# Gain products of the second token half and of the context on VectorE, and GLA tiles turned one product earlier

## The diff under test

VectorE instead of GpSimd makes the gain products of the context tiles in front of MLA, of the second half of the x tiles in front of MLA (with the product with the last norm's row), and of the second half of all tiles in front of GLA. The turns of the two context tiles in front of MLA stand one product later in the MLP's order. The banks of the turns in front of MLA are listed tile by tile, and the rotation of the banks from the latents on starts at bank 4 instead of 0. VectorE's split of x tile 0 stands ahead of its scaling of x tile 3. In front of GLA, TensorE turns tile t before the product of tile t - 1 instead of behind it.

```diff
--- before.py
+++ after.py
@@ -964,11 +964,16 @@
         q.wait_ge(S.norm_row_load, ("mod", i))
         q.e.tensor_tensor(gain[:, :], gain[:, :], self.mod_spare[i][:, :], ALU.mult).then_inc(*S.mod_gain_row.of((i, c)))
 
-    def pool_mod_tile(self, q, i, t, half):
+    def made_gained(self, i, t, half):
+
+        by_dve = half == 1 or i == 0 and t >= XT
+        return self.S.dve if by_dve else self.S.gained
+
+    def gained_tile(self, q, i, t, half):
         S, sl = self.S, slice(512 * half, 512 * half + 512)
         q.wait_ge(S.mod_gain_row, (i, "all"))
         q.e.tensor_tensor(self.mod_z[i][t][:, sl], self.second_tiles()[t][:, sl], self.mod_gain[i][self.cond_of(t)][:, sl],
-                          ALU.mult).then_inc(*S.gained.of((("mod", i), t, half)))
+                          ALU.mult).then_inc(*self.made_gained(i, t, half).of((("mod", i), t, half)))
 
     def act_mod_square(self, q, src, junk, total, key):
 
@@ -1000,7 +1005,7 @@
         q.wait_ge(S.norm_row_load, ("mod", i))
         for half in range(2):
             sl = slice(512 * half, 512 * half + 512)
-            q.wait_ge(S.gained, (st, t, half))
+            q.wait_ge(self.made_gained(i, t, half), (st, t, half))
             q.e.scalar_tensor_tensor(z[:, sl], z[:, sl], r, self.mod_shift[i][c][:, sl], ALU.mult, ALU.add).then_inc(*S.mod_scaled.of((st, t, half)))
 
     def mod_place(self, t, half):
@@ -1926,8 +1931,8 @@
                         self.pe_modulation(q, l, 4 * (c - 1) + 2 * g + n // XT)
                     if l + 1 < DEPTH and c == 4 and g and end and t >= 2:
                         self.pe_tile_norm(q, self.after_mlp(l), t - 2)
-                    if l + 1 == DEPTH and c == 4 and 8 * g + n in (7, 8):
-                        self.pe_mod_tile(q, 0, 8 * g + n - 3)
+                    if l + 1 == DEPTH and c == 4 and 8 * g + n in (8, 9):
+                        self.pe_mod_tile(q, 0, XT + 8 * g + n - 8)
 
     def pe_widening_start(self, q, l):
 
@@ -2109,10 +2114,9 @@
 
 
     def mod_banks(self, i, t):
-        if i == 0 and t >= XT:
-            return (0, 1)
-        used = self.bank["l0"] if i == 0 else self.bank["v"][0]
-        return [b for b in range(8) if b not in used]
+        if i == 0:
+            return ((2, 3), (0, 1), (2, 3), (0, 1), (0, 1), (2, 3))[t]
+        return [b for b in range(8) if b not in self.bank["v"][0]]
 
     def between_sum(self, t, half):
         return self.tiny[:, 18 + 2 * t + half:19 + 2 * t + half]
@@ -2135,24 +2139,16 @@
         q.wait_ge(S.mod_gain_row, (0, 0))
         gain = self.mod_gain[0][0]
         q.e.tensor_tensor(gain[:, :], gain[:, :], self.norm_row[:, :], ALU.mult).then_inc(*S.mod_gain_row.of((0, "all")))
-        q.wait_ge(S.context_load, 0)
-        for t in range(XT, T):
-            for half in range(2):
-                self.pool_mod_tile(q, 0, t, half)
-        for half in range(2):
-            for t in range(XT):
-                sl = slice(512 * half, 512 * half + 512)
-                q.wait_ge(S.added, (l, 3, half, t))
-
-                q.wait_ge(S.normed, (st, XT + min(t, 1), 1))
-                q.wait_ge(S.mod_product, (l, 11))
-                if half:
-                    q.e.tensor_tensor(self.xg[:, t, :], self.x[:, t, sl], self.norm_row[:, sl], ALU.mult).then_inc(*S.gained.of(("between", t, 1)))
-                self.pool_mod_tile(q, 0, t, half)
-                if half == 0:
-                    q.wait_ge(S.gained, (st, t, 0))
-                    q.wait_ge(S.square, ("between", t, 0))
-                    q.e.tensor_tensor(self.x[:, t, sl], self.x[:, t, sl], self.norm_row[:, sl], ALU.mult).then_inc(*S.gained.of(("between", t, 0)))
+        for t in range(XT):
+            sl = slice(0, 512)
+            q.wait_ge(S.added, (l, 3, 0, t))
+
+            q.wait_ge(S.normed, (st, XT + min(t, 1), 1))
+            q.wait_ge(S.mod_product, (l, 11))
+            self.gained_tile(q, 0, t, 0)
+            q.wait_ge(S.gained, (st, t, 0))
+            q.wait_ge(S.square, ("between", t, 0))
+            q.e.tensor_tensor(self.x[:, t, sl], self.x[:, t, sl], self.norm_row[:, sl], ALU.mult).then_inc(*S.gained.of(("between", t, 0)))
 
     def act_between_square(self, q, t, half):
         sl = slice(512 * half, 512 * half + 512)
@@ -2161,7 +2157,7 @@
 
     def act_gained_square(self, q, t, half):
         sl = slice(512 * half, 512 * half + 512)
-        q.wait_ge(self.S.gained, ("between", t, half))
+        q.wait_ge(self.S.dve if half else self.S.gained, ("between", t, half))
         self.act_mod_square(q, self.between_gained(t, half), self.mlp_junk[:, sl], self.mod_sum(t, half), (("mod", 0), t, half))
 
     def act_between_root(self, q, t):
@@ -2181,8 +2177,8 @@
         if n == 6:
             for t in range(XT, T):
                 self.act_mod_root(q, 0, t)
-        if n in (7, 8):
-            self.act_mod_upper(q, 0, n - 3)
+        if n in (8, 9):
+            self.act_mod_upper(q, 0, XT + n - 8)
         if 8 <= n < 12:
             self.act_between_square(q, n - 8, 0)
         if 10 <= n < 14:
@@ -2204,13 +2200,24 @@
         if n == 5:
             for t in range(XT, T):
                 self.dve_mod_mean(q, 0, t, True)
+        if n == 5:
+            q.wait_ge(S.context_load, 0)
+            for t in range(XT, T):
+                for half in range(2):
+                    self.gained_tile(q, 0, t, half)
         if n == 6:
             for t in range(XT, T):
                 self.dve_mod_tile(q, 0, t)
-        if n in (7, 8):
-            self.dve_mod_lower(q, 0, n - 3)
+        if n in (8, 9):
+            self.dve_mod_lower(q, 0, XT + n - 8)
         if n >= 12:
-            t = n - 12
+            t, sl = n - 12, slice(512, 1024)
+            q.wait_ge(S.added, (DEPTH - 1, 3, 1, t))
+            q.wait_ge(S.row_load, "between")
+            q.wait_ge(S.normed, (st, T - 1, 1))
+            q.wait_ge(S.mod_product, (DEPTH - 1, 11))
+            q.e.tensor_tensor(self.xg[:, t, :], self.x[:, t, sl], self.norm_row[:, sl], ALU.mult).then_inc(*S.dve.of(("between", t, 1)))
+            self.gained_tile(q, 0, t, 1)
             if t:
                 self.dve_mod_tile(q, 0, t - 1)
             e = self.between_scale(t)
@@ -2222,9 +2229,9 @@
             q.e.scalar_tensor_tensor(self.mod_scale(t), e, EPS, self.mod_sum(t, 0), ALU.mult, ALU.add).then_inc(*S.mean.of((st, t)))
 
     def dve_between_end(self, q):
+        self.dve_mod_lower(q, 0, 0)
         self.dve_mod_tile(q, 0, XT - 1)
-        for t in range(2):
-            self.dve_mod_lower(q, 0, t)
+        self.dve_mod_lower(q, 0, 1)
 
     def act_between_scale(self, q):
         S, r = self.S, self.tiny[:, 26:26 + XT]
@@ -2253,7 +2260,7 @@
 
     def plan_mla_banks(self):
 
-        turn, bank = Turn(range(8)), {}
+        turn, bank = Turn([4, 5, 6, 7, 0, 1, 2, 3]), {}
         bank["l0"], bank["l1"] = turn.take(T), turn.take(T)
         for g in range(4):
             bank["uq", g] = turn.take(T)
@@ -2727,10 +2734,9 @@
             self.pool_mod_gain(q, 1, c)
         S.mod_gain_row.also((1, "all"))
         self.pool_gate_weights(q)
-        for g in range(2):
-            for t in range(T):
-                q.wait_ge(S.added, ("mla", g, t))
-                self.pool_mod_tile(q, 1, t, g)
+        for t in range(T):
+            q.wait_ge(S.added, ("mla", 0, t))
+            self.gained_tile(q, 1, t, 0)
 
     def dve_mla_output(self, q):
         S = self.S
@@ -2746,11 +2752,12 @@
                     if t:
                         self.dve_mla_mean(q, t - 1)
                 if end and g:
-
                     if t == 0:
                         self.dve_mla_mean(q, T - 1)
                         self.dve_mla_gated(q, g, t)
                     self.dve_mla_add(q, g, t)
+                    q.wait_ge(S.added, ("mla", 1, t))
+                    self.gained_tile(q, 1, t, 1)
                     if t + 1 < T:
                         self.dve_mla_gated(q, g, t + 1)
                     if t >= 3:
@@ -2930,8 +2937,8 @@
                                  lambda t, g=g: [(S.gla_act, ("v", g, t))], need)
         if g == 0:
             for t in range(1, T):
+                self.pe_mod_tile(q, 1, t)
                 next(product)
-                self.pe_mod_tile(q, 1, t)
         run((product, 1))
 
     def act_gla_values(self, q, g):
```

## The computation

```python
# end of the first block
    h2 = rms_norm(x, norm_mlp_w)
    x = x + jnp.square(jax.nn.relu(h2 @ w_ff1)) @ w_ff2
...
    return rms_norm(x, final_norm_w)
# each layer i of the second block (i = 0: MLA, i = 1: GLA)
    sx, scx, gx = (m[:, None, :] for m in modulation(c, ada_w[i], ada_b[i]))
    sc, scc, gc = modulation(c_ctx, ada_w[i], ada_b[i])
    hx = rms_norm_2(x, norm_g[i]) * (1 + scx) + sx
    hc = rms_norm_2(ctx, norm_g[i]) * (1 + scc) + sc
    yc, yx = mixer(hc, hx, ...)          # begins with hc @ w_in and hx @ w_in
    x = x + gx * yx
    ctx = ctx + gc * yc                  # only after the MLA layer
```

## Baseline

| What | Value |
|---|---|
| time, median of three runs | 2546.89 us |
| span of the profiled execution | 2547.0 us |
| that execution's own time | 2548.75 us |
| busy: TensorE / VectorE / ScalarE / GpSimd | 2405.4 / 1266.7 / 1017.6 / 367.4 us |
| GpSimd gain products of x between the blocks (L970) | 8, mean 1487 ns |
| GpSimd products with the last norm's row, second half (L2150) | 4, mean 1288 ns |
| GpSimd gain products in front of GLA (L970) | 12, mean 1296 to 1304 ns |
| a VectorE product or sum of 128x512 in SBUF (L2774) | 0.69 us |
| gain rows of the first modulation ready (L2137 starts, takes) | 1597.47, 2.39 us |
| last MLP product ends, first latent product begins | about 1630.3, 1637.5 us |

### One profiled run, no edit

The page is one execution under the profiler, slowest core; times in us unless marked ns, Lnnn a source line. Parts: engine busy times, 40 slices in busy tenths (PEclk is TensorE's granted clock), DMA queues, the critical chain, the costliest instruction groups (busy, mean ns, idle before and its releaser), DMA issues.

```text
span 2547.0 us, 31408 instructions
## 1 busy us (share of the span) xinstructions
PE 2405.4 (94%) x12615; PEld 1926.8 (76%) x12615; DVE 1266.7 (50%) x2559; ACT 1017.6 (40%) x1841; POOL 367.4 (14%) x429
## 2 busy tenths in 40 slices
PE   7999999999999999999999999899999999899767
PEld 5767778877778867777887777698777777788546
DVE  4454665443343445556443433623565654462584
ACT  3344323433222244423442332443554552373662
POOL 1012000100001012100100001500422343101230
PEclk9999999999999999999999999899999999999889
DMA  4212222333432222222324335120000003122001
GB/s 160 77 65 75 83 75 99 108 113 136 150 132 100 90 77 71 71 83 75 137 91 161 112 136 174 44 76 27 10 19 26 22 14 109 35 90 75 33 9 50
DMA packets 104865, 209.38 MB, mean 82 GB/s; under 512 B 11225, under 2 KB 18280, under 8 KB 104592
## 3 DMA queue, kind: packets, MB, share of 16 engines
q1 hardware_dynamic: 92736, 168.31, 19.9%
q0 software_dynamic: 11984, 39.06, 4.6%
HBM read 205.21 MB, written 2.15 MB: 81 GB/s over the span
## 4 chain that ended last, share of the span: by engine, by line
PE 81%; DVE 9%; ACT 6%; issue 2%; POOL 1%; DMA 1%; SPq 0%; DVEq 0%; ACTq 0%; POOLq 0%
PE ps L737 23%; PE ps L739 22%; PE ps L738 22%; PE ps L2578 2%; PE ps L2595 2%; DVE w_lo L710 2%; ACT w_hi L699 1%; PE ps L2034 1%; PE ps L1316 1%; PE ps L1338 1%; PE ps L2462 1%; PE ps L1689 1%; PE ps L1326 1%; ACT gla_Qt L3188 1%; PE ps L907 1%
## 5 line engine op out<-in xcount | busy, mean ns | idle before, releaser
L710 DVE TENSOR_TENSOR w_lo<-w_stage,w_hi 128x1024 fp32r<-128x1024 f32 (+4 forms) x328 | 373.6, 1181 | 533.4 <-ACT w_hi L699 531.1
L699 ACT ACTIVATE w_hi<-w_stage 128x1024 fp32r<-128x1024 f32 (+4 forms) x328 | 313.4, 1004 | 453.7 <-PE ps L739 453.7
L737 PE MATMUL ps<-hx_hi,w_hi 128*128 128x512 f32 (+2 forms) x1080 | 427.9, 396 | 2.7 <-DVE hx_lo L872 2.7
L739 PE MATMUL ps<-hx_hi,w_lo 128*128 128x512 f32 (+2 forms) x1080 | 415.7, 385 | 0.0
L738 PE MATMUL ps<-hx_lo,w_hi 128*128 128x512 f32 (+2 forms) x1080 | 415.7, 385 | 0.0
L737 PEld LDWEIGHTS ps<-hx_hi,w_hi 128*128 128x128 f32 (+1 forms) x1080 | 202.1, 187 | 59.5 <-issue 18.9
L739 PEld LDWEIGHTS ps<-hx_hi,w_lo 128*128 128x128 f32 (+1 forms) x1080 | 202.1, 187 | 42.8
L738 PEld LDWEIGHTS ps<-hx_lo,w_hi 128*128 128x128 f32 (+1 forms) x1080 | 202.5, 187 | 41.0 <-issue 1.4
L737 PE MATMUL ps<-w_hi,hx_hi 128*128 128x512 f32 (+1 forms) x512 | 205.3, 401 | 4.9 <-DVE hx_lo L1036 4.9
L737 PE MATMUL ps<-w_hi,hidden_hi 128*128 128x512 f32 x512 | 202.8, 396 | 0.0
L738 PE MATMUL ps<-w_lo,hidden_hi 128*128 128x512 f32 x512 | 200.0, 391 | 0.0
(11 more groups left out here) (471 smaller groups left out, 4216.2 us busy)
## 6 DMA issues: line engine op xcount, KB each, us to landing
w_stage<-in_w_ff SPq DMA_DIRECT2D x64, 1024.0 KB, 5.3
w_stage<-in_w_in SPq DMA_DIRECT2D x44, 1024.0 KB, 5.1
ada_stage<-in_ada_w POOLq DMA_DIRECT2D x24, 1024.0 KB, 5.7
w_stage<-in_gla_w_in SPq DMA_DIRECT2D x12, 1024.0 KB, 5.1
w_stage<-in_w_out SPq DMA_DIRECT2D x8, 1024.0 KB, 5.0
w_stage<-in_mla_w_in SPq DMA_DIRECT2D x6, 1024.0 KB, 5.2
w_stage<-in_w_proj_att SPq DMA_DIRECT2D x4, 1024.0 KB, 5.1
w_stage<-in_w_proj_mlstm SPq DMA_DIRECT2D x4, 1024.0 KB, 5.1
```

Of the source, the lines that this page charges most:

```text
L699: q.e.activation(hi[:, k, :], self.staged(i)[:, k, :], ACT.Copy).then_inc(*S.w_hi.of(part))
L710: q.e.tensor_tensor(lo[:, k, :], self.staged(i)[:, k, :], hi[:, k, :].bitcast(F32), ALU.subtract).then_inc(*S.w_lo.of(part))
L737: e.matmul(out, a[0], b[0], start=start, stop=False)
L739: return e.matmul(out, a[1], b[0], start=False, stop=stop)
```

## Timing with the edit

The edit saved 0.55% of the run time.

The changed kernel takes 2534.35 us (median of 4 executions, 2530.6 to 2535.93) against 2547.3 us: a ratio of 0.9945, 95% interval 0.9933 to 0.9958, or 12.95 us less. The profiled execution has a span of 2532.3 us against 2547.0.

What follows compares the result with a forecast made beforehand. The prediction took TensorE to set the end, standing still where the modulation is made. It counted 1.8 + 3 + 5.8, about 10.5 us, before MLA and 1.5 us in GLA, and predicted 2535 us, between 2528 and 2542.

Steps and rivals of the forecast that it cites:

- The wait of 5.4 us for the last MLP sums: Between MLP and MLA: TensorE's 5.4 us wait for banks 6 and 7 goes, as first turns use banks 0 to 3.
- The pair of scaled halves: Second token half before MLA: without GpSimd beside it, VectorE's pair takes 1.42 us instead of 3.47, a tile about 4.2 against 4.5.
- 5.8 us were counted as saved: End of MLP to end of first latent half: TensorE's loss falls from 8.8 us to about 3, waiting for the first split.
- The context wait: Context turns between MLP and MLA, one product (2.7 us) later: TensorE waits about 2.9 us instead of 4.8, saving 1.8.
- The half-speed stretch behind that wait: Behind the context wait: the lowered clock goes too, worth about 3 us, since a 2.7 us wait before GLA left it at 1.0.
- In GLA 1.5 us were counted: In GLA: turning one tile ahead hides 7.1 us of split waits, but most moves to the turns as VectorE limits; 1.5 us saved.
- The rotation of the banks: All later banks, from the latents on, rotated by four: counted as nothing; the slower case gave 2 us in each attention group.

## Afterwards

### Why the prediction was right

The main cause of the 12.95 us: between the MLP and MLA, TensorE waits less for banks that the last MLP sums still hold, for scaled tiles and for their splits, 4.2 us instead of 11.5, and spends less time at half clock behind these waits. That stretch went from 72.65 to 62.15 us, 10.5 us less. 7.1 of them lie at the end of the MLP, where two parts act on the same wait: with the second half's products put back on GpSimd alone 4.14 us of them were lost, with the turns of the x tiles put back into banks 6 and 7 alone 4.34, with both 6.55. The rest is the context's turn one product later (3.14 us lost with the context's turns and products put back as they were). Another 2.55 us come from GLA's turns one product earlier, all lost with that order undone; but the changed kernel's trace kept its clock there. In three of six traces with the same GLA program the clock fell to half in that half, which then took 19.01 us instead of 17.42, and only 0.96 us of the gain were left.

Point by point:

- The wait of 5.4 us for the last MLP sums would go, as the first turns use other banks: right. It is gone, and 3.7 us of it are back with banks 6 and 7 alone put back.
- The pair of scaled halves would take 1.42 us instead of 3.47 with GpSimd silent, and a tile 4.2 us of VectorE: right in the first (1.41), and the tile took 3.78.
- From the end of the MLP on, 5.8 us were counted as saved, with about 3 us of waiting left: the term was too small. TensorE waited 1.8 us for the first split, and the stretch that holds it won 7.1 us.
- The context wait would go from 4.8 to about 2.9 us since the turn comes one product later: right, 2.4 us. The four VectorE products that were counted with it are not needed for it: with them on GpSimd and the later place kept, TensorE waited 2.6 us.
- The half-speed stretch behind that wait, worth about 3 us, would go as well: wrong for the changed kernel. This step rested on one wait of 2.7 us in front of GLA behind which the clock had stayed at 1.0. The clock fell in the changed kernel behind 2.39 us of waiting, to 0.66 in the window from 1605 to 1610 us against 0.56 before. The context's stretch won 3.4 us instead of the 4.8 that were counted with the clock. Of six traces with the later turn, the clock fell there in four and stayed in two; with both the second half's products and the banks undone it stayed, behind a wait of 2.38 us, and the context's stretch took 27.57 us, 5.0 less than before. So what this step counted comes in some executions and not in others.
- In GLA 1.5 us were counted, with VectorE as the limit. The gain was 2.55 us where the clock held and 0.96 where it fell. Between the turns of the third and the fourth tile lie 5.07 us (2172.61 to 2177.68), so something holds TensorE below its 3.7 us a tile, as was said. It isn't VectorE's work alone: it idles 0.33 to 0.94 us a round for ScalarE's split, and ScalarE waits 2.99 us a round for VectorE's sum. The two engines wait for each other in turn. What went are the last two waits of 1.07 us, for the splits of the context tiles, which come when that round is over. With the turns' order alone as before, the half took 19.98 us, so the gain needs the order.
- The rotation of the banks was counted as nothing: right. MLA took 524.3 to 524.4 us with either rotation.

That the sum came out so near, 12.0 us counted against 13.05 in these stretches and 12.95 in the medians, is in part luck: the 1.4 us that the clock did not give back in the profiled execution are made up by the 1.3 and 1.05 us that were won more elsewhere, and the last of these hangs on the clock as well.

### What to carry to other kernels

Where a matmul engine turns tiles between two stages, list the banks that the stage in front still holds and put the first turns elsewhere. Put a product that is ready ahead of a turn that isn't, and turn one tile ahead where each product waits for the split of its own tile. Parts that end the same wait have to be undone together as well as alone: 4.14 and 4.34 us were lost alone, but 6.55 together. Two products more a tile cost VectorE 1.4 us here, while on GpSimd they lengthened the pair of VectorE instructions beside them from 1.42 to 3.51 us.

### What the runs showed of the hardware

A short wait of TensorE lowered its clock in one run and not in another that has the same program there. With the x tiles' turns back in banks 6 and 7 and the second half's products back on GpSimd, the context's turn, which that leaves alone, waited as long as in the changed kernel, and the clock stayed. Its row in TensorE's timeline:

```profile
1604.16 1.32 PE L1024 MATMUL ps<-constant_columns,modulated_ctx 128*128 128x128 f32 x8 [2.38 <-DVE modulated_ctx L1009]
```

and the window behind it, at a clock of 1.00:

```profile
1605.00:1610.00 5.00, 5.00 (x29) 4.27 (x29) 5.00 (x5) 2.94 (x7) 4.31 (x3) 1.00 0.00 0
```

The stretch took 27.57 us there and 29.18 in the changed kernel, where the clock fell to half from about 1606 to 1609.4 us. The same happened in GLA the other way round. First the changed kernel, then the one with the second half's products between the blocks back on GpSimd alone, whose GLA program is the same (TensorE's timeline):

```profile
2184.19 1.23 PE L1024 MATMUL ps<-constant_columns,gla_modulated 128*128 128x128 f32 x8 [2.53 <-DVE hx_lo L1041]
...
2185.95 0.40 PE L737 MATMUL ps<-w_hi,hx_hi 128*128 128x512 f32 x1
```

```profile
2185.76 1.31 PE L1024 MATMUL ps<-constant_columns,gla_modulated 128*128 128x128 f32 x8 [2.53 <-DVE hx_lo L1041]
...
2188.14 0.63 PE L737 MATMUL ps<-w_hi,hx_hi 128*128 128x512 f32 x1
```

After waits of equal length, a matmul took 0.40 us in one and 0.63 in the other, and the first GLA half 17.42 and 19.01 us. In all, the clock fell behind the context's wait in four of six traces, and behind this one in three of six. So a clock that held behind one such wait is no ground to count on it behind the next. The Trainium skill, "TensorE: Matmul & The Clock Gate", section "What's actually happening", says that the point at which the clock changes depends on where in the gate's own free-running rhythm the work falls, and varies between runs; the 2.38 and 2.39 us waits that went different ways fit that.

MLA took between 522.5 and 527.8 us in programs that don't differ there, and the rest behind GLA's first half either 337.5 to 337.7 or 339.6 to 339.7 us. In the last attention group the granted clock differed. The changed kernel's windows, and those of the kernel with the second half's products on GpSimd at the same place of the program:

```profile
2031.50:2041.50 10.00, 7.75 (x31) 5.76 (x29) 5.34 (x11) 3.40 (x8) 0.01 (x1) 0.73 0.00 0
2041.50:2051.50 10.00, 8.85 (x63) 7.75 (x62) 5.23 (x18) 5.72 (x15) 5.53 (x6) 0.76 0.00 1
```

```profile
2036.10:2046.10 10.00, 6.38 (x35) 4.66 (x35) 6.22 (x15) 4.81 (x11) 1.73 (x2) 1.00 0.00 0
2046.10:2056.10 10.00, 9.86 (x75) 8.46 (x74) 5.44 (x19) 5.92 (x15) 5.77 (x6) 0.83 0.00 0
```

In all eight traces the rest took the shorter time where GLA's first half had taken 17.42 us, and the longer where it had taken 19.01 us or more. So an earlier end of that half may be worth about 2 us more behind it; that it is the cause isn't shown.
